# A transformer block kernel: the mixer's output projection begun one stage earlier, norm scales moved into ScalarE's activations, one GpSimd panel held back

## The diff under test

- `rwkv_out`: the first panel of `w_out` (rows 0 to 511, columns 0 to 511) is multiplied here, one tile of 128 tokens after another, between the group norm's own matmuls. Its rounding and remainder, and those of the retention half of `latT`, are made in the fourth scan. Several buffers have new places so that this is free.
- `project_mixed` has three panels left, ordered row half first, and splits only the rwkv half of `latT`.
- The scale 1/D or 1/64 and the epsilon of the norms go into ScalarE's Sqrt and Ln as `scale` and `bias`; VectorE's instruction for that is gone, and Ln reads PSUM. In retention the result has two buffers.
- In retention GpSimd reduces its second panel only once the first pair's scaled queries are written.

```diff
-    def mean(self, dve, j):
-
-        c = self.ms[:, j:j + 1]
-        dve.wait_ge(self.squared, j + 1)
-        self.nc.vector.tensor_scalar(c, c, 1.0 / D, EPS, ALU.mult, ALU.add).then_inc(self.meaned, 1)
-
     def root(self, act, j):
-        act.wait_ge(self.meaned, j + 1)
-        self.nc.scalar.activation(self.rt[:, j:j + 1], self.ms[:, j:j + 1], ACT.Sqrt).then_inc(self.rooted, 1)
+        act.wait_ge(self.squared, j + 1)
+        self.nc.scalar.activation(self.rt[:, j:j + 1], self.ms[:, j:j + 1], ACT.Sqrt, bias=self.g.eps[:, 0:1], scale=1.0 / D).then_inc(self.rooted, 1)
     def scale(self, dve, j):
@@ -644,14 +639,14 @@
...
-        dve.wait_ge(self.squared, self.ahead(j, 1) + 1)
-        self.step.link(dve, self.nc.vector.tensor_tensor(d, d, self.ms[:, j, 1:2], ALU.add))
+        dve.wait_ge(self.squared, self.ahead(j, 0) + 1)
         self.nc.vector.tensor_scalar(d, d, 1.0 / D, EPS, ALU.mult, ALU.add).then_inc(self.meaned, 1)
     def root(self, act, j):
         act.wait_ge(self.meaned, j + 1)
-        self.nc.scalar.activation(self.rt[:, j:j + 1], self.ms[:, j, 0:1], ACT.Sqrt).then_inc(self.rooted, 1)
+        act.wait_ge(self.squared, self.ahead(j, 1) + 1)
+        self.nc.scalar.activation(self.rt[:, j:j + 1], self.ms[:, j, 1:2], ACT.Sqrt, bias=self.ms[:, j, 0:1], scale=1.0 / D).then_inc(self.rooted, 1)
     def add(self, dve, j, x, x_ready):
...
+            g.stream.reduce_until(pool, g.stream.taken + 1)
+            pool.wait_ge(reached, 1)
             g.stream.reduce_until(pool, g.stream.taken + 2)
...
-                act.wait_ge(meaned, hp + 1)
-                nc.scalar.activation(rt[:], rt[:], ACT.Ln).then_inc(logged, 1)
+                act.wait_ge(summed, hp + 1)
+                if hp >= 2:
+                    act.wait_ge(normed, hp - 1)
+                nc.scalar.activation(rt[hp % 2][:], ms[:], ACT.Ln, bias=g.eps[:, 0:1], scale=1.0 / HD).then_inc(logged, 1)
                 act.wait_ge(logged, hp + 1)
-                nc.scalar.activation(rt[:], rt[:], ACT.Exp, scale=-0.5).then_inc(rooted, 1)
+                nc.scalar.activation(rt[hp % 2][:], rt[hp % 2][:], ACT.Exp, scale=-0.5).then_inc(rooted, 1)
...
-            def mean(hp):
-                dve.wait_ge(summed, hp + 1)
+            def norm(hp):
+                dve.wait_ge(rooted, hp + 1)
                 if hp:
                     step.settle(dve)
-                V.tensor_scalar(rt[:], ms[:], 1.0 / HD, EPS, ALU.mult, ALU.add).then_inc(meaned, 1)
-
-            def norm(hp):
-                dve.wait_ge(rooted, hp + 1)
                 both = [gates[:, 4 * d + hp, :] for d in range(2)]
-                scale = rt[:].rearrange("p b (i d t) -> p b i d t", i=2, d=2)
+                scale = rt[hp % 2][:].rearrange("p b (i d t) -> p b i d t", i=2, d=2)
...
-        act.wait_ge(self.vared, 2)
-        self.nc.scalar.activation(self.sq[:], self.sq[:], ACT.Ln).then_inc(self.logged, 1)
-        act.wait_ge(self.logged, 1)
         for d in range(2):
+            act.wait_ge(self.square_summed, d + 1)
+            self.nc.scalar.activation(self.sq[:, d], self.banks[1][d][:], ACT.Ln, bias=self.g.eps[:, 1:2], scale=1.0 / HD).then_inc(self.logged, 1)
+        for d in range(2):
+            act.wait_ge(self.logged, d + 1)
             self.nc.scalar.activation(self.sq[:, d], self.sq[:, d], ACT.Exp, scale=-0.5).then_inc(self.rooted, 1)
...
-    def variance(self, dve):
-
-        for d in range(2):
-            dve.wait_ge(self.square_summed, d + 1)
-            self.nc.vector.tensor_scalar(self.sq[:, d], self.banks[1][d][:], 1.0 / HD, GN_EPS, ALU.mult, ALU.add).then_inc(self.vared, 1)
...
+                elif mixed and job == "T2":
+                    st.round_until(act, p0 + mods.n_panel + 1)
+                    x, hi, lo = mixed
+                    for k in range(HK):
...
+            if mixed:
+                st.reduce_until(pool, p0 + mods.n_panel + 1)
+                x, hi, lo = mixed
+                for k in range(HK):
+                    pool.wait_ge(mixed_rounded, k + 1)
...
+        acc = [tmp.enter_context(nc.psum_tensor(f"rwo{hp}_p{i}", [P, T], F32)) for i in range(4)]
+        out = RwkvOut(nc, g, hp, f, low, par, latT, [acc[0:2], acc[2:4], acc[0:2]])
         @block.sync
         def _(sp):
             out.load(sp)
-            st.load_until(sp, st.taken)
+            st.load_until(sp, p0 + 1)
         @block.gpsimd
         def _(pool):
-            st.reduce_until(pool, st.taken + 1)
+            st.reduce_until(pool, p0 + 2)
         @block.tensor
         def _(pe):
+            def tile(j):
+                return dense_half(nc, begun[j][:], lambda a, k: part(a, k)[:, j * P:(j + 1) * P], lambda b, k: w[b][:, k, :], 0)
+
             out.sums(pe)
+            w = st.take_split(pe)
+            tile(0)
+            out.square_sums(pe)
+            tile(1)
             out.gates(pe)
-            out.square_sums(pe)
+            tile(2)
+            tile(3).then_inc(st.used, 1)
         @block.scalar
         def _(act):
-            st.round_until(act, st.taken + 1)
             out.squares(act)
+            st.round_until(act, p0 + 2)
             out.root(act)
-            st.round_until(act, st.taken + 2)
         @block.vector
         def _(dve):
             out.centre(dve)
-            out.variance(dve)
...
-            for n in range(n_panel):
+            for n in range(1, n_panel):
                 w = st.take_split(pe)
-                if n < 2:
-                    pe.wait_ge(reduced, HK * (n + 1))
-                elif n == 2:
-                    pe.wait_ge(post.copied, 1)
+                if n == 2:
+                    pe.wait_ge(reduced, HK)
                 for j in range(NT):
-                    last = dense_half(nc, acc[NT * (n // 2) + j][:], lambda a, k: parts[a][:, k, j * P:(j + 1) * P],
-                                      lambda b, k: w[b][:, k, :], n % 2)
-                    if n % 2 and j + 1 < NT:
+                    if n == 1 and j == 1:
+                        post.rows(pe)
+                    elif n == 1 and j == 2:
+                        pe.wait_ge(post.copied, 1)
+                    last = dense_half(nc, acc[NT * (n % 2) + j][:], lambda a, k: part(a, k)[:, j * P:(j + 1) * P],
+                                      lambda b, k: w[b][:, k, :], n // 2)
+                    if n >= 2 and j + 1 < NT:
                         last.then_inc(filled, 1)
                 last.then_inc(st.used, 1)
-                if n == 0:
-                    post.rows(pe)
...
-            st.round_until(act, p0 + 1)
-            for k in range(KD):
-                nc.scalar.copy(hi[:, k], xT[:, k]).then_inc(rounded, 1)
+            for k in range(HK, KD):
+                nc.scalar.copy(part(0, k), xT[:, k]).then_inc(rounded, 1)
             st.round_until(act, p0 + n_panel)
             for c in range(2):
...
-            for k in range(KD):
-                dve.wait_ge(rounded, k + 1)
-                nc.vector.tensor_tensor(lo[:, k], xT[:, k], hi[:, k].bitcast(F32), ALU.subtract).then_inc(reduced, 1)
             post.spread_out(dve)
+            for k in range(HK, KD):
+                dve.wait_ge(rounded, k - HK + 1)
+                nc.vector.tensor_tensor(part(1, k), xT[:, k], part(0, k).bitcast(F32), ALU.subtract).then_inc(reduced, 1)
...
-        st.add_wide(a["w_out"], 0, 0, D)
+        for r in range(0, D, D // 2):
+            for c in range(0, D, WIDE):
+                st.add((a["w_out"][r:r + D // 2, c:c + WIDE], 0), row=WIDE)
...
+            mixing = first.enter_context(ExitStack())
+            banks = [mixing.enter_context(nc.psum_tensor(f"w_out_o{i}", [P, WIDE], F32)) for i in range(NT)]
+            rwkv_out(nc, g, 3, fs[3], low, par, latT, lambda i, k: (ret_hi, lat_lo)[i][:, k], banks)
```

More of the change, by code:

```diff
@@ L374, in _ @@
         def _(pool):
+            nc.gpsimd.memset(g.eps[:, 0:1], EPS)
+            nc.gpsimd.memset(g.eps[:, 1:2], GN_EPS)
             nc.gpsimd.memset(raw[:], 0.0).then_inc(padded, 1)
@@ L517, in __init__ @@
         self.squared = g.sem(name + "_squares")
-        self.meaned = g.sem(name + "_mean_ready")
         self.rooted = g.sem(name + "_root_ready")
@@ L855, in retention @@
     summed = sem("ret_sums_ready")
-    meaned = sem("ret_mean_ready")
     logged = sem("ret_logs_ready")
@@ L866, in retention @@
         sq = tmp.enter_context(nc.sbuf_tensor("ret_sq", [P, 2, T], F32))
-        rt = tmp.enter_context(nc.sbuf_tensor("ret_rt", [P, 2, T], F32))
+        rt = [tmp.enter_context(nc.sbuf_tensor(f"ret_rt{i}", [P, 2, T], F32)) for i in range(2)]
         sc = [tmp.enter_context(nc.psum_tensor(f"ret_s{e}", [P, NT, P], F32)) for e in range(2)]
@@ L924, in sums @@
                 if hp:
-                    pe.wait_ge(meaned, hp)
+                    pe.wait_ge(logged, hp)
                 for b in range(2):
@@ L982, in _ @@
             for hp in range(4):
-                mean(hp)
                 if hp + 2 < 4:
@@ L1338, in __init__ @@
```

(68 more changed lines are left out.)

## What the kernel has to compute

```python
h = rms_norm(x, g_pre_mix) * (1.0 + sc1) + sh1
u = h @ w_in
# retention group: y per head, then a norm over the head's 64 values, then a gate
# rwkv group: scan, then a group norm over the head's 64 values, then a gate
lat = concatenate([ret_lat, rwkv_lat], axis=-1) @ w_out      # 512 x 1024 by 1024 x 1024
x = x + gt1 * rms_norm(lat, g_post_mix)
h2 = rms_norm(x, g_pre_ffn) * (1.0 + sc2) + sh2
x = x + gt2 * rms_norm(ec_moe(h2, ...), g_post_ffn)          # 16 experts
# then a second block of two layers (attention, gated convolution, two MLPs), RMS norm ahead of each part
```

## Baseline

| | before |
|---|---|
| median of three runs | 3108.92 us (3098.65 to 3113.44) |
| profiled execution | 3108.82 us, span 3107.0 us |
| PE busy | 2805.1 us (90%) |
| VectorE / ScalarE / GpSimd busy | 1140.1 / 920.5 / 785.0 us |
| retention: first and last instruction | 211.44 us, 275.55 us |
| last output stage of rwkv: first and last | 870.90 us, 888.61 us |
| `project_mixed`: first and last | 889.34 us, 961.13 us |
| DMA rate between about 1010 and 1480 us (the experts) | 364 to 427 GB/s |

### Profiler output for the unedited kernel

The page is one execution under the profiler, slowest core; times in us unless marked ns, Lnnn a source line. Parts: engine busy times, 40 slices in busy tenths (PEclk is TensorE's granted clock), DMA queues, the critical chain, the costliest instruction groups (busy, mean ns, idle before and its releaser), DMA issues. The chain is left out here.

```text
span 3107.0 us, 56077 instructions
## 1 busy us (share of the span) xinstructions
PE 2805.1 (90%) x25293; PEld 2162.7 (70%) x25293; DVE 1140.1 (37%) x1572; ACT 920.5 (30%) x1462; POOL 785.0 (25%) x218
## 2 busy tenths in 40 slices
PE   6977988888876988989899999988999999899998
PEld 4765877777754433333589989986888778678887
DVE  3434765765437000101454556363111113321111
ACT  3123232432222110110344555543322222132222
POOL 3320431231120000000232232222343434334442
PEclk9989999999977999999899999998999999999999
DMA  6111201012021899999322221321233222223321
GB/s 256 55 31 39 69 17 60 25 39 100 31 90 54 364 427 426 427 427 426 138 82 69 69 78 58 82 81 55 84 101 100 95 68 95 81 81 96 95 95 55
DMA packets 171633, 397.68 MB, mean 128 GB/s; under 512 B 9551, under 2 KB 99636, under 8 KB 146036
## 3 DMA queue, kind: packets, MB, share of 16 engines
q1 hardware_dynamic: 170416, 390.70, 34.4%
q10 hardware_dynamic: 980, 3.40, 0.3%
HBM read 387.71 MB, written 4.19 MB: 126 GB/s over the span
## 5 line engine op out<-in xcount | busy, mean ns | idle before, releaser
L179 POOL TENSOR_TENSOR weight_ring_lo<-weight_ring,weight_hi 128x2048 fp32r<-128x2048 f32 (+1 forms) x144 | 656.8, 4561 | 1993.4 <-ACT weight_hi L168 1942.5
L168 ACT CAST weight_hi<-weight_ring 128x2048 fp32r<-128x2048 f32 (+1 forms) x144 | 271.1, 1884 | 677.6 <-PE mlp_o L213 247.3
L213 PE MATMUL a_o<-weight_hi,latT_hi 128*128 128x512 f32 x576 | 177.6, 431 | 2.5 <-PEq L3364 2.5
L213 PE MATMUL a_o<-weight_ring_lo,latT_hi 128*128 128x512 f32 x576 | 158.4, 397 | 0.0
L213 PE MATMUL a_o<-weight_hi,latT_lo 128*128 128x512 f32 x576 | 157.7, 396 | 0.0
L1907 POOL TENSOR_TENSOR rws_E<-rws_AT,rw_tri 128x768 f32<-128x768 f32 x40 | 84.0, 2123 | 278.9 <-DVE rws_AT L1796 179.1
L213 PE MATMUL mlp_o<-weight_hi,mlp_hid_hi 128*128 128x512 f32 x512 | 138.8, 393 | 9.8 <-issue 9.8
L3240 DVE TENSOR_TENSOR x<-x,mlp_o 128x512 f32<-128x512 f32 x64 | 44.0, 687 | 281.4 <-PE mlp_o L213 281.4
L213 PEld LDWEIGHTS a_o<-weight_hi,latT_hi 128*128 128x128 f32 x576 | 133.4, 274 | 16.9 <-issue 8.2
L3225 DVE TENSOR_TENSOR mlp_hid<-mlp_hid,mlp_h 128x512 f32<-128x512 f32 x64 | 41.2, 684 | 272.7 <-ACT mlp_hid L3200 272.7
L213 PEld LDWEIGHTS a_o<-weight_ring_lo,latT_hi 128*128 128x128 f32 x576 | 134.5, 270 | 8.2
(11 more groups left out here) (618 smaller groups left out, 5558.7 us busy)
## 6 DMA issues: line engine op xcount, KB each, us to landing
weight_ring<-in_mlp_w SPq DMA_DIRECT2D x64, 1024.0 KB, 5.2
weight_ring<-in_a_wqkv SPq DMA_DIRECT2D x36, 1024.0 KB, 5.0
weight_ring<-in_w_up SPq DMA_DIRECT2D x32, 1024.0 KB, 20.4
weight_ring<-in_w_gate SPq DMA_DIRECT2D x31, 1024.0 KB, 22.2
weight_ring<-in_w_down SPq DMA_DIRECT2D x31, 1024.0 KB, 20.8
weight_ring<-in_w_mod SPq DMA_DIRECT2D x24, 1024.0 KB, 6.0
weight_hi_spare<-in_w_up SPq DMA_DIRECT2D x12, 1024.0 KB, 20.1
weight_hi_spare<-in_w_gate SPq DMA_DIRECT2D x12, 1024.0 KB, 22.5
```

What stands on the lines that cost most here:

```text
L168: self.nc.scalar.copy(self.view(self.hi[:, q % 2], p, True), self.view(self.slots[self.slot[p]], p, True)).then_inc(self.hi_ready, 1)
L179: self.nc.gpsimd.tensor_tensor(self.view(self.lo[:, s], p, True), self.view(self.slots[s], p, True), self.view(self.hi[:, q % 2], p, True) ...
L213: last = nc.tensor.matmul(dst, left(a, HK * r + k), right(b, k), start=(r + a + b + k == 0), stop=(r == 1 and a == 1 and k == HK - 1))
```

## A guess before measuring

TensorE was taken as busy 90% of the span, with the change acting where it is not. Projection 18.5, tail and post norm 4, other norms and scans 3, retention 7.5: 33 us less, so 3076 us, range 3064 to 3090.

## Measured

New time over old: 0.9954, so close to no change.

The changed kernel took 3088.19 us, median of seven runs (3083.96 to 3098.01), beside 3104.92 us of the kernel before in as many (3098.65 to 3113.44). The ratio is 0.9954, 95% interval 0.994 to 0.9968: a gain of 0.46%, under half of what was forecast (33 us of 3108.92, 1.06%).

What follows compares the result with a forecast made beforehand.

Steps and rivals of the forecast that it cites:

- the `w_out` projection starts one stage earlier: Output stage and projection: first panel inside the output stage, second right after the barrier; 18.5 us, without the tail's gain.
- one panel of 10.9 us less: Projection's own stage: the first panel, four tiles of 2.72 us, runs inside the output stage instead, saving its 10.9 us.
- a start 5.5 us earlier: Projection: the second panel needs only the retention half, so it starts at about 891 us instead of 896.4.
- 2 us of low clock: Projection: about 2 us that the first panel lost at the low clock is saved.
- 2 us in the tail: Projection's tail: VectorE's two small sums leave each tile's chain, about 0.7 us a tile, so 2 us.
- the four tiles would lengthen the output stage by 1.3 us: Last output stage: its end is set by VectorE's chain; the first panel's four tiles lengthen it by about 1.3 us.
- nothing outside the touched stages changes: Experts: bound by their weight stream, but fed by ring slots that come free earlier too; no amount was given.
- Retention, GpSimd's second panel: Retention: held back, the panel runs while VectorE is idle and no longer holds up its scaled queries; 3.8 us.
- Retention, the last pair: End of retention: the third pair's Ln reads PSUM directly, ready before VectorE wants it; last loop closes about 3.7 us earlier.
- Norms: VectorE's small sums leave the chains: 2 us in the tail, 2 in the experts' post norm, 1 in other norms.
- The scans: Three group norms inside scans give 2 us; the fourth scan's added ScalarE and GpSimd work lies in gaps, uncharged.
- The strongest way to the other side: GpSimd stalls VectorE in the fourth scan, tiles delay group norm, experts' stream returns the rest: 3112 us; slower had chance 0.02.

## Looking back

### Why the prediction was right in its direction and wrong in its size

The prediction was 3076 us (3064 to 3090), 33 us faster than before; the kernel took 3088.19. It gained 16.7 us by the medians and 14.3 by the ratio of 0.9954: half of the forecast, or less. The time lies in the range. The sum started from 3108.92 us; seven runs of the kernel before have a median of 3104.92.

- **Main cause of the gain: the `w_out` projection starts one stage earlier. Mechanism right, the amount partly by luck.** The prediction counted one panel of 10.9 us less, a start 5.5 us earlier, 2 us of low clock and 2 us in the tail: 20.5 us. The stretch from the last output stage to the router went from 91.1 to 71.1 us, 20.0 less. With the projection alone put back, the stretch takes 87.0 us and the kernel 3103.74. So the move gave 15.9 us where 18.5 were expected, and the norms' scale 4.1 where 2 were; the two misses offset each other. The term of the earlier start is the one that was too large. From the output stage's first matmul to the projection's first in its own stage TensorE needs 25.5 us before, 22.8 with the norms' scale alone and 19.3 after the change: the move itself makes that start 3.5 us earlier, not 5.5. It was said that the four tiles would lengthen the output stage by 1.3 us; TensorE's last tile ends 1.0 us behind VectorE's chain.
- **Main cause of the shortfall: 32 bytes. The step that failed is that nothing outside the touched stages changes**, put as "the experts are bound by their weight stream, but it is fed by ring slots that come free earlier too", with no charge, and no term at all for the front. The stage did start earlier (997.5 us instead of 1019.6); the stream itself became slower. The new 32-byte buffer for the epsilons lies ahead of the weight ring and moves it from byte 20224, a multiple of 256, to 20256. The experts' stream fell from 427 to 420 GB/s (+8.2 us) and the front's from 367 to 341 (+3.0 us): 11 us given back. The kernel before with nothing but 32 unused bytes there takes 1.0034 times its time (10.5 us more) and shows rates of 420 and 343 GB/s; the changed kernel with its buffer at the far end of SBUF streams at 427 and 368 again and takes 3073.22 us. That is 0.9907 (0.9877 to 0.9937) of the kernel before, a gain of about 29 us of the 33 forecast.
- **Retention, GpSimd's second panel. Right.** It was to give 3.8 us: the scaled query that lasted 4.99 us under GpSimd's subtraction is now over in 1.66 us together with its neighbour, and TensorE's wait of 3.90 us is gone; its first outputs come 6.7 us into retention instead of 10.6. The Trainium skill, "SBUF — State Buffer", section "Who interferes with whom", says that a VectorE instruction with two SBUF inputs and a GpSimd instruction that reads SBUF block one another for the whole of the one that came first. The trace agrees: the query ran from 216.94 to 221.93 and GpSimd's panel ended at 221.37.
- **Retention, the last pair. Mechanism right, size uncertain by the clock.** The third pair's Ln no longer waits for VectorE (4.83 us before, 0.77 us for TensorE now), and 3.7 us were expected from the last loop. Retention gave 5.5 us in all (65.1 to 59.6) instead of 7.5; the last pair's outputs ran at 1.2 GHz in this execution (1.98 us for eight matmuls). With the projection put back and the same retention code they ran at 2.4 GHz (1.08 us), and retention took 56.8 us. With the new buffer moved instead, they ran at 1.2 GHz again (1.97 us, 59.7 us). In three kernels with the old retention code they ran at 2.4 GHz, after idle times of 1.6 to 2.5 us where the new code has 3.2. So the low clock may be a cost of the change that the prediction had no term for; two executions out of three do not show it for certain.
- **Norms. More than expected in one place, not to be read in the others.** With the projection put back, the stretch of output stage and projection is 4.1 us shorter than before. The prediction had 2 us of it in the tail (its 0.7 us a tile would be 2.8 for four tiles), and had expected nothing for the output stage's own chain, which gave 2.7. It had 2 us more in the experts' post norm and 1 elsewhere. The stretch behind the experts takes 1643.5 and 1642.1 us in two kernels with the old norms and 1642.1, 1639.9 and 1641.9 in three with the new: 3 us cannot be told from that.
- **The scans: neither the 2 us expected nor a cost can be read.** They were 594.4 us before and 595.1 after, but 587.8 in the kernel before with 32 unused bytes and 587.1 in the changed kernel with its buffer moved. Two kernels of the same instructions lie 6.6 us or more apart, and not in the direction of the 32 bytes: once the kernel with them is the shorter, once the one without. So nothing of 2 us shows there.
- **The strongest way to the other side did not come.** GpSimd's new work in the fourth scan was to stall VectorE. It lies in the gap (from 805.0 to 814.5 us), and from the end of the third scan to that of the fourth it takes 866.88 - 752.31 = 114.6 us. With the projection put back, and so without that work, it takes 114.0 us; in the kernel before 121.2, and in that kernel with 32 unused bytes 113.2. Nor was it the experts' stage giving the time back because work came earlier: with the projection put back, it is just as long (452.1 us).

What remains open: the changed kernel with its buffer moved is 15 us faster than without, by medians of two sessions, while the two stretches whose rates changed explain 11. The scans differ by 8 us between the two profiled executions, and the interval of that ratio is 9 us wide to either side.

### What to carry to other kernels

Look at the addresses that a change moves, not only at its instructions: where a stage is bound by its weight stream, keep the start of the landing buffers at a multiple of 256 bytes, as in the two fast kernels here, and put small new tables behind them or on the other side. Starts 32 bytes above and 64 bytes below such a multiple were slower; a multiple of 128 that is not one of 256 was not run. Compare the rate of DMA-bound stages before and after as the first thing; a busy share of 1.00 at fewer GB/s says that the engines waited for no work, and that the transfers themselves took longer.

### What the runs showed of the hardware

A shift of the landing buffers by 32 bytes cost the more, the smaller the packets were: 427 to 420 GB/s in the experts' stage, 367 to 341 in the front. An estimate of the cost, from rates and packets: in the experts' stage most packets have 8 KB, and at 427/16 and 420/16 GB/s for each DMA engine one takes 307 and 312 ns; in the later part of the front packets of about 1 KB run at about 385 and 350 GB/s, so 43 and 47 ns. In both it is 4 to 5 ns a packet.

DMA lines of the kernel before, from 4 to 34 us:

```profile
DMA packets 8970, 11.85 MB, mean 395 GB/s; under 512 B 351, under 2 KB 8424, under 8 KB 8712
```

and of the changed kernel:

```profile
DMA packets 8349, 10.93 MB, mean 364 GB/s; under 512 B 335, under 2 KB 8091, under 8 KB 8091
```

The Trainium skill, "DMA: Bandwidth & Descriptors", section "How a descriptor splits into AXI transactions", says, in the words of reads, that a transaction must start from an address aligned to 256 bytes, so that the first transaction of a descriptor which starts elsewhere begins at the boundary below. Worked out from that, an estimate: a packet of 1 KB or 8 KB off a boundary takes one transaction more. The trace agrees in direction: of the kernels run here only the two whose ring starts at byte 20224, the kernel before and the changed one with its buffer moved, reach 367 GB/s in the front and 427 in the experts' stage. Those whose ring starts at 20256 (32 bytes more) or 20160 (64 less) do not, and the estimated cost per packet is about the same at both lengths. Which side of the transfer pays it, no run here shows.

The other surprise is TensorE's: with the ring and the rounded panels 64 bytes lower, matmuls of 512 columns took 394 ns in the profile instead of 389, and the stretch behind the experts grew by 25 us. With everything 32 bytes higher they stayed at 389. Whether the address or the distance between the operands does it, no run here shows.
